# Causal attention of a prompt: two heads' row blocks taken in turn, with their rotary scores on the two halves of TensorE's rows

**Profiler page.** One profiled execution on the slowest core, in us unless ns is written; L12 is line 12 of the kernel. 1 busy time (PEld: TensorE's weight loads), 2 busy tenths in 40 slices (PEclk: granted clock), 3 DMA queues, 4 the chain that ended last, 5 costly groups with the idle time before them and its releaser, 6 DMA issues.

```text
span 1460.7 us, 31008 instructions
## 1 busy us (share of the span) xinstructions
PE 1424.8 (98%) x11156; PEld 1300.5 (89%) x11156; DVE 910.8 (62%) x1506; ACT 676.9 (46%) x1281; POOL 562.9 (39%) x552
## 2 busy tenths in 40 slices
PE   7999999999999999999999999999999999999997
PEld 6999999999999999998986666766989999999997
DVE  5732437599999992226457643443579999995323
ACT  5333345366666672216313544543275666665111
POOL 2342111145555553431330044441325655553433
PEclk9999999999999999999999999999999999999998
DMA  4243322222222333222321099981313222222231
GB/s 167 74 144 99 119 73 102 92 87 88 95 106 89 112 109 100 79 94 83 113 73 33 15 285 289 282 262 40 116 34 116 88 95 106 89 95 99 80 102 64
DMA packets 56714, 160.19 MB, mean 110 GB/s; under 512 B 7633, under 2 KB 27602, under 8 KB 55330
## 3 DMA queue, kind: packets, MB, share of 16 engines
q1 hardware_dynamic: 50466, 137.82, 28.3%
q0 software_dynamic: 6144, 20.98, 4.7%
HBM read 150.72 MB, written 8.05 MB: 109 GB/s over the span
## 4 chain that ended last, share of the span: by engine, by line
PE 45%; DVE 5%; issue 2%; ACT 1%; POOL 0%; SPq 0%; DMA 0%; POOLq 0%; ACTq 0%; DVEq 0%
PE lin L2287 15%; PE lin L2641 12%; PE lin L2859 4%; PE px L2898 2%; PE px L2936 2%; PE lin L2357 1%; PE px L2903 1%; PE px L2867 1%; PE px L2847 1%; PE lin L2813 1%; PE lin L2793 1%; PE px L2414 1%; PE px L2922 0%; PE lin L2830 0%; PE lin L2829 0%
## 5 line engine op out<-in xcount | busy, mean ns | idle before, releaser
L717 POOL TENSOR_TENSOR w_l<-w_raw,w_h 128x1408 fp32r<-128x1408 f32 (+1 forms) x50 | 143.9, 2878 | 271.6 <-ACT w_h L838 150.1
L712 POOL TENSOR_TENSOR w_l<-w_raw,w_h 128x1024 fp32r<-128x1024 f32 (+2 forms) x42 | 108.2, 2575 | 276.7 <-ACT w_h L838 266.9
L2287 PE MATMUL lin<-xg_h,w_h 128*128 128x272 f32 x848 | 194.1, 301 | 13.2 <-DVE xg_l L1458 10.6
L2287 PE MATMUL lin<-xg_l,w_h 128*128 128x272 f32 x848 | 183.5, 288 | 0.0
L2287 PE MATMUL lin<-xg_h,w_l 128*128 128x272 f32 x848 | 183.4, 288 | 0.0
L2641 PE MATMUL lin<-xq_h,w_h 128*128 128x272 f32 x576 | 166.4, 289 | 3.8 <-DVE xq_l L1844 2.2
L2641 PE MATMUL lin<-xq_h,wq_r 128*128 128x272 f32 x864 | 169.3, 289 | 0.6 <-ACT part L1133 0.6
L2641 PE MATMUL lin<-xq_h,w_l 128*128 128x272 f32 x576 | 166.0, 288 | 0.0
L2641 PE MATMUL lin<-xq_l,w_h 128*128 128x272 f32 x576 | 165.4, 287 | 0.0
L2287 PEld LDWEIGHTS lin<-xg_h,w_h 128*128 128x128 f32 x848 | 136.9, 189 | 20.8 <-issue 13.8
L838 ACT ACTIVATE w_h<-w_raw 128x1024 fp32r<-128x1024 f32 (+2 forms) x71 | 77.3, 1089 | 167.1 <-PE lin L2287 140.0
(11 more groups left out here) (407 smaller groups left out, 3231.4 us busy)
## 6 DMA issues: line engine op xcount, KB each, us to landing
wq_raw<-w SPq DMA_DIRECT2D x38, 1024.0 KB, 4.9
w_raw<-w SPq DMA_DIRECT2D x61, 512.0 KB, 3.5
w_raw<-w SPq DMA_DIRECT2D x30, 704.0 KB, 4.1
pages<-cache SPq DMA_DIRECT2D x128, 160.0 KB, 3.8
pages<-cache POOLq DMA_DIRECT2D x128, 160.0 KB, 3.9
St<-state SPq DMA_DIRECT2D x4, 1024.0 KB, 5.6
gla_s<-St SPq DMA_DIRECT2D x4, 1024.0 KB, 3.9
w_raw<-w SPq DMA_DIRECT2D x4, 576.0 KB, 3.6
```

What stands on the lines that cost most here:

```text
L712: g.tensor_tensor(w_l[:, p % 2, 0:n], raw_panel(p)[:, 0:n], w_h[:, p % 2, 0:n].bitcast(F32), ALU.subtract).then_inc(w_lo, 1)
L717: g.tensor_tensor(w_l[:, p % 2, 0:n], w_raw[:, p % 2, 0:n], w_h[:, p % 2, 0:n].bitcast(F32), ALU.subtract).then_inc(w_lo, 1)
L2287: last = mm(lin[:, 2 * out_set + half, 0:HALF], w[:, slot, (w0 + k) * P:(w0 + k + 1) * P], (v[ch] if isinstance(v, list) else v[:, ch, :]) ...
```

**Starting point.**

- median of 3 timed runs: 1462.53 us (1462.47 to 1462.77)
- span of the profiled execution: 1460.7 us
- what the timed runs have beyond that span: 1.8 us
- attention of the prompt, first score to last value product: 774.5 to 843.2 us, 68.7 us (4.7% of the span)
- PE busy over the whole span: 98%
- granted TensorE clock, whole span and this stage: 0.997 and 1.00 of full speed

**Task.**

```python
s = (q_nope @ k_nope.T + q_rope @ k_rope.T) * scale   # 128 and 64 wide; k_rope is shared by all heads
s = where(k_pos <= q_pos, s, -inf)
pr = softmax(s)
o = pr @ v
```

**Modification.** Blocks are taken in another order. `head_block(n)` gives, for each pair of heads, block 0 of the even head, block 0 of the odd head, block 1 of the even head, and so on. `scores(n)` now holds only the 128-row matmul. The rotary parts of blocks `n` and `n + 1` (two heads, same query block) are issued together by `rotary_scores(n)`, each over 64 rows, the even head's on rows 0 to 63 of the array and the odd head's on rows 64 to 127, into two different banks. `pt` has two buffers, one for each head of a pair. The value products, and the splits of their results, follow in pairs.

```diff
-        pt = at("pt", Z + 26112, [P, 4, SEQ])
+        pt = [at("pt0", Z + 26112, [P, 4, SEQ]), at("pt1", scr_off, [P, 4, SEQ])]
...
+        def head_block(n):
+            g, r = divmod(n, 2 * TILES)
+            return 2 * g + r % 2, r // 2
...
             def probs_turned(n):
-                h, qb = divmod(n, TILES)
+                h, qb = head_block(n)
                 act.wait_ge(pt_ps, n + 1)
-                if h:
-                    act.wait_ge(pv_ps, h)
-                fn(pt[:, 0:qb + 1, qb * P:(qb + 1) * P],
+                if h >= 2:
+                    act.wait_ge(pv_ps, h - 1)
+                fn(pt[h % 2][:, 0:qb + 1, qb * P:(qb + 1) * P],
...
-                if n % TILES == 1 and n > TILES:
-                    head_hi(n // TILES - 1)
+                if n > 2 * TILES and n % (2 * TILES) in (1, 2):
+                    head_hi(2 * (n // (2 * TILES)) - 1 - n % 2)
                 probs_turned(n)
...
-                if n % TILES == 2 and TILES < n < NM - TILES:
-                    head_lo(n // TILES - 1)
+                if 2 * TILES < n < NM - TILES and n % (2 * TILES) in (2, 3):
+                    head_lo(2 * (n // (2 * TILES)) - 2 + n % 2)
...
                 mm(sc_bank[n % 4][:, 0:keys], q[:, h, qb * P:(qb + 1) * P], kn[:, h, 0:keys], start=True, stop=False)
-                mm(sc_bank[n % 4][:, 0:keys], q[:, 8 + h // 2, qb * P:(qb + 1) * P], krz[:, h % 2, 0:keys],
-                   start=False, stop=True).then_inc(sc_ps, 1)
+
+            def rotary_scores(n):
+
+                for e in range(2):
+                    h, qb = head_block(n + e)
+                    keys, rows = causal_keys(qb), slice(ROPE * e, ROPE * e + ROPE)
+                    mm(sc_bank[(n + e) % 4][:, 0:keys], q[rows, 8 + h // 2, qb * P:(qb + 1) * P], krz[rows, e, 0:keys],
+                       start=False, stop=True, tile_position=(ROPE * e, 0)).then_inc(sc_ps, 1)
...
             def values(h):
-                pe.wait_ge(pt_done, TILES * (h + 1))
+                pe.wait_ge(pt_done, 2 * TILES * (h // 2 + 1) - 1 + h % 2)
...
                 if n + 3 < NM:
                     scores(n + 3)
+                    if n % 2 == 0:
+                        rotary_scores(n + 2)
...
                 turn_probs(n)
-                if n % TILES == 0 and n:
-                    values(n // TILES - 1)
-            values(H_M - 1)
+                if n >= 2 * TILES and n % (2 * TILES) < 2:
+                    values(2 * (n // (2 * TILES)) - 2 + n % 2)
+            values(H_M - 2)
+            values(H_M - 1)
```

More of the change, by code:

```diff
@@ L2116, in norm_probs @@
             def norm_probs(n):
-                keys = causal_keys(n % TILES)
+                keys = causal_keys(head_block(n)[1])
                 dve.wait_ge(pe_done, n + 1)
@@ L2846, in values @@
                 for kt in range(TILES):
-                    last = mm(pv_bank[h % 2][:, kt * P:SEQ], vm[:, kt, h * VD:(h + 1) * VD], pt[:, kt, kt * P:SEQ],
+                    last = mm(pv_bank[h % 2][:, kt * P:SEQ], vm[:, kt, h * VD:(h + 1) * VD], pt[h % 2][:, kt, kt * P:SEQ],
                               start=kt == 0, stop=kt == TILES - 1, skip_group_check=True)
@@ L2872, in _ @@
             scores(1)
+            rotary_scores(0)
             pe.wait_ge(evac, T_M3)
```

**Predicted.** Bound by a loop of hand-overs, not one engine: four pairs of heads, each 1.65 us longer, make 6.6, less 1.3 of page wait: 5.3; span 1466.0, plus 1.8 gives 1467.8 us. Range 1464.4 to 1471.2.

**Effect.** Slower: a run takes 0.52% more time than it did.

The change makes the kernel slower: 1470.91 us (1467.18 to 1471.32, 5 runs) against 1462.53 us (1462.29 to 1462.77, 5 runs), ratio of the means 1.0052, 95% interval 1.0040 to 1.0064 (all ratios below are of means too). The forecast was 1467.8 us, the range up to 1471.2. The profiled execution has a span of 1468.6 us where the sum gave 1466.0.

A forecast was written before the change was run, and what follows sets the result against it.

The forecast's parts named there:

- the sum: Profiled span of 1460.7 us plus a shift of 5.3 us gives 1466.0; the timed median stands 1.8 above.
- The loop: Hand-overs between engines from one 384-key rotary pair to the same pair two heads later: 18.0 us, 16.38 before.
- Steps 2 to 4: Even head's 384-key maxima 0.99 us; `head_lo` 0.60; odd head's 256-key normalisation and two transposes to the next score 0.87.
- step 10: PE's value product, 384-key scores, transpose, value product, 384-key scores: 5.73 us, while DVE has nothing left.
- Overlap: Both 64-row halves of a rotary pair work at once: 2.18 us less PE work per pair of heads.
- The rival without overlap: Both halves use all columns and don't overlap: 20.0 us for two heads, 1475.6 us in total; chance 0.10.
- Crossings: PE's changes into 64-row tiles and back: 0.20 us in, 0.15 out, 0.75 per pair of heads; ends zero and double.
- The rival of free crossings: Changes of tile shape cost nothing and the loop of hand-overs alone remains: 1464.8 us; chance 0.10.
- The faster rival: PE's work decides if DVE has some 5.7 us of work during the two value products: 1454.5 to 1459.4 us; chance 0.09.
- The page's wait: PE's 1.29 us wait for a page at 847.32; 1.3 of the 6.6 us delay goes into it, leaving 5.3.
- steps 2 to 8: From even head's 384-key maxima to the 512-key normalisation and four transposes: PE mostly waits, as two blocks reach DVE together.
- The second buffer only relaxes a wait: The second `pt` was given no gain: ACT has 4.05 us of work in 8.19 and stays covered.

**Why the prediction was right, and where not.**

- **The loop** was right: 18.0 us for two heads forecast, 17.98 measured. Steps 2 to 4 took 1.00, 0.59 and 0.87 us (819.16, 820.16, 820.75, 821.62), step 10 with its way in 5.82 (830.37 to 836.19) against 5.73 plus a gap. The wait of DVE at the value products (3 us or more forecast; 3.03 seen over the second, after 1.05 behind the first) and PE's wait ahead of the 256-key transposes (0.99) are there.
- **Overlap**: full, as taken. A pair's two halves start 0.01 us apart, and the second pass follows 0.43 us after the first. The rival without overlap is out.
- **Crossings**: 0.20 in and 0.15 out were right in sum. The parts are 0.09 ahead of the pair (817.47 + 0.65 to 818.21), 0.11 for weights that come cold (first pass 0.43, second 0.32), and about 0.15 after. The rival of free crossings is out.
- **The faster rival** failed at the point named for it: DVE did not have 5.7 us of work at hand. One block further ahead it has more, and then the tiles stop costing, though they still gain nothing.
- **The page's wait**: PE no longer waits for a page at the end of the stage, as the sum had it.
- **What the sum left out** is the clock: every duration came from rows at full clock, and PE's waits were counted as time alone ("In steps 2 to 8 PE mostly waits"). In the profiled execution two stretches of half clock followed, worth about 2.6 of the 7.9 us by which its span grew. Where the clock was 0.998 the sum holds: those runs took 1467.18 and 1467.49 us, the forecast was 1467.8.
- **The range** held in part by luck. Its upper end, 1471.2, stood for crossings of double price and for the start and tail. The crossings had their single price, and the median came to 1470.91, 0.3 us from that end, by the clock, which the range did not mean.
- **"The second buffer only relaxes a wait"** was wrong as a price. That wait was the link that closed the loop before, and without it the kernel before gains 3.7 us. The change contains this gain and loses more, by the pair order (1.0 us for two heads) and its rotary pairs (1.5).

**What to carry to other kernels.**

When engines hand work to each other in a loop, add up the loop and not the engine's work: 2.18 us less on TensorE for two heads came with a longer loop, because results came in pairs and later. A packed pair must be issued early enough for the engine behind it to have something in hand: here one block earlier ended the loss. That alone is not a gain: 16.09 us for two heads, against 16.13 without packing. Try each part of a change alone: the second buffer, there to serve the pair order, gained 3.7 us, more than any run with tiles.

**What the runs showed of the hardware.**

- Waits of about 1 us each, with PE busy for 1.39 of 3.00 us in one place and 1.08 of 3.60 in another, were followed by stretches of 3.4 us at half clock, in some runs and at changing places; the same 1.39 of 3.00 us one loop later was not. One such stretch cost 1.23 us.
- Two fp32 matmuls of 64 rows on the same columns, into two banks, run wholly side by side: starts 0.01 us apart, and 0.43 us from the first pass of 384 keys to the second, 0.11 of it for the cold weights.
- A way into 64-row tiles and back cost 0.35 us in fp32, alone (0.29 + 0.06 around a 512-key block) and in pairs (0.09 + 0.11 + 0.15) alike.
